# A hybrid decoder block on eight cores: deeper software pipelines, and weights in contiguous slabs

### What does this kernel compute?

```python
def reference(x, positions, ...):
    xn   = rms_norm(x, g_pre_mix)
    proj = xn @ w_in                                  # [q 1024 | k 256 | v 256 | u 1024]
    q, k = rotary(q, positions), rotary(k, positions)
    attn = sliding_window_attention(q, k, v, sinks)   # 16 heads of 64, 4 kv heads, window 128
    y    = s5_ssm(u, a_re, a_im, log_dt, ...)         # 64 groups of 16 channels, 64 complex states each
    z    = gelu(y)
    ssm  = z * sigmoid(z @ w_glu + b_glu)
    mix  = concat([rms_norm(attn, g_attn_out), rms_norm(ssm, g_ssm_out)]) @ w_o
    h    = x + rms_norm(mix, g_post_mix)
    hn   = rms_norm(h, g_pre_ffn)
    ff   = (silu(hn @ w_gate) * (hn @ w_up)) @ w_down # d_ff 5632
    return h + rms_norm(ff, g_post_ffn)
```

### What was edited?

The host now stores `w_in`, `w_glu`, `w_gate`, `w_up` and `w_down` as slabs, so that a weight transfer reads one contiguous run of 8 or 16 KB for each partition. The SSM channels are permuted on the host, so that a tile of u or z is read or written with one DMA of 4 KB runs instead of eight DMAs. The u tiles have three buffers instead of two. In the prologue the SSM constants come before the norms, and the first projections start after four row tiles. In the recurrence `bu` runs two pairs ahead, and rotary results of q have eight buffers. In the GLU stage the sum of squares lags by four steps instead of two, and in both attention stages exponentials and values lag further behind the scores. In the output projection the residual is done in two halves and the second norm comes one step later; the first unit of the feed-forward part and its operand sums start within and around the last steps of the output projection.

The diff, cut to its core:

```diff
@@ -78,13 +78,14 @@
 NORMZ = {}
 for _z in sorted(SC):
     _a = _z
-    while ztime(_a) < ztime(_z) + 12.5:
+    while ztime(_a) < ztime(_z) + 17.5:
         _a += 1
-    AVZ.setdefault(_a, []).append(SC[_z])
+    assert _a not in AVZ
+    AVZ[_a] = [SC[_z]]
 for _z in AVZ:
     for _k in AVZ[_z]:
         if _k % 4 == 3:
-            NORMZ.setdefault(min(_i for _i in (26, 34, 42, 48) if _i >= _z) if _z < 48 else _z, []).append(_k // 4)
+            NORMZ.setdefault(min(_i for _i in (28, 36, 44, 48) if _i > _z) if _z < 47 else _z + 1, []).append(_k // 4)
 ZCONV = {3: 0, 4: 1, 6: 2, 8: 3, 10: 4, 12: 5, 14: 6, 15: 7}
 
...
@@ -202,19 +208,19 @@
     identd = din("ident", [128, 128])
     ctabd = din("ctab", [128, 256])
     gvecs = din("gvecs", [5, D])
-    w_in = din("w_in", [D, 2560])
-    w_glu = din("w_glu", [1024, 1024])
+    w_in = din("w_in", [10, 128, 4096])
+    w_glu = din("w_glu", [2, 128, 4096])
     w_o = din("w_o", [D, D])
-    w_gate = din("w_gate", [D, DFF])
-    w_up = din("w_up", [D, DFF])
-    w_down = din("w_down", [DFF, D])
+    w_gate = din("w_gate", [22, 128, 4096])
+    w_up = din("w_up", [22, 128, 4096])
+    w_down = din("w_down", [44, 128, 2048])
     b2d = din("b2", [128, 2, 512])
     c2d = din("c2", [128, 2, 512])
     out = nc.dram_tensor("out", [L, D], F32, kind="ExternalOutput").ap()
     hscr = dscr("hscr", [L, D], F32)
...
+    uscr = dscr("uscr", [8, 8, 128, 256], BF16)
+    zscr = dscr("zscr", [8, 8, 128, 256], BF16)
     glscr = dscr("glscr", [128, 4, 1024], BF16)
     woscr = dscr("woscr", [8, 128, 2, 2048], BF16)
     xscr = dscr("xscr", [128, 16, 1024], BF16)
...
@@ -246,8 +252,8 @@
         qT = sb("qT", QO, [128, 8, 2048], BF16)
         kT = sb("kT", KVO, [128, 2, 17 * 128], BF16)
         v1 = sb("v1", KVO + 8704, [128, 17, 4, 65], BF16)
-        ws = [sb("ws", WSO + 16 * KB * i, [128, 16, 512], BF16) for i in range(2)]
-        wh = [sb("wh", WSO + 8 * KB * i, [128, 16, 256], BF16) for i in (0, 1, 3)]
+        ws = [sb("ws", WSO + 8 * KB * i, [128, 16, 256], BF16) for i in range(4)]
+        wh = [ws[i] for i in (0, 1, 3)]
         cosT = sb("cosT", CO, [128, 16, 32], F32)
         snT = sb("snT", CO + 2048, [128, 16, 2, 32], F32)
...
@@ -294,8 +300,9 @@
         rA = [sb("rA", RK + 3072 * i + 1024, [128, 256], F32) for i in range(2)]
         rB = [sb("rB", RK + 3072 * i + 2048, [128, 256], F32) for i in range(2)]
         qr = [sb("qr", RK + 6144 + 512 * i, [128, 256], BF16) for i in range(4)]
+        qr8 = [sb("qr8", QO + 16 * KB + 512 * i, [128, 256], BF16) for i in range(8)]
         qr2 = [sb("qr2", RK + 6144 + 1024 * i, [128, 512], BF16) for i in range(2)]
-        uring = [sb("uring", SO + 4096 * i, [128, 8, 256], BF16) for i in range(2)]
+        uring = [sb("uring", o_, [128, 8, 256], BF16) for o_ in (SO, SO + 4096, c1 + 2944 + 4096)]
         tabF = [sb("tabF", SO + 8 * KB + 2048 * i, [128, 2, 256], F32) for i in range(2)]
         tabB = [sb("tabB", SO + 12 * KB + 1536 * i, [128, 3, 256], BF16) for i in range(2)]
...
@@ -438,7 +440,7 @@
                 if i >= 3:
                     te.wait_ge(a_pe, i - 2)
                 for c in range(16):
-                    m = mm(ps[:, i % 3, :], lhsT=ws[h][:, c, blk * 128:(blk + 1) * 128], rhs=xnT[:, c, tb * 512:(tb + 1) * 512],
+                    m = mm(ps[:, i % 3, :], lhsT=ws[2 * h + blk // 2][:, c, blk % 2 * 128:blk % 2 * 128 + 128], rhs=xnT[:, c, tb * 512:(tb + 1) * 512],
                            start=(c == 0), stop=(c == 15))
                 m.then_inc(p_pj, 1)
...
@@ -488,11 +490,11 @@
             def bu(q):
                 b8, g8, q4 = q // 4, 2 * (q % 4), q % 4
                 if q4 == 0:
-                    te.wait_ge(d_ur[b8 % 2], 128 * (b8 // 2 + 1))
+                    te.wait_ge(d_ur[b8 % 3], 16 * (b8 // 3 + 1))
                     te.wait_ge(d_at[b8 % 3], 16 * (b8 // 3 + 1))
                 if q >= 2:
                     te.wait_ge(v_pa, 2 * (q - 1))
-                AT, U = A1Ts[b8 % 3], uring[b8 % 2]
+                AT, U = A1Ts[b8 % 3], uring[b8 % 3]
                 for par in range(2):
                     for ri in range(2):
                         m = mm(ps[64 * par:64 * par + 64, 3 + q % 2, ri * 256:(ri + 1) * 256],
...
@@ -636,10 +638,12 @@
                 if U == 0 or (U == 44 and i < 3):
                     te.wait_ge(v_xc, 10 * blk + ({4: 2, 2: 2, 5: 4, 7: 4, 6: 6, 3: 8, 1: 10}[k] if U == 0 else 10))
                 if p == 0:
-                    te.wait_ge(a_os, 64)
-                elif p < 8:
                     te.wait_ge(v_ad, 96)
                     te.wait_ge(a_ex, 64)
+                elif p in (6, 7):
+                    te.wait_ge(a_os, 57 + p)
+                elif p < 6:
+                    pass
                 elif 308 <= p < 316:
                     te.wait_ge(a_dn, 32)
                 else:
...
@@ -677,30 +681,38 @@
                                            stop=(fc == NFC - 1))
                             m.then_inc(p_dn, 1)
 
-            for tt in range(5):
+            for tt in range(4):
                 x_tile(tt)
-            for n in range(11):
+            for n in range(4):
                 u_group(n)
-                x_tile(5 + n)
-            for n in range(11, 16):
+            for tt in range(4, 8):
+                x_tile(tt)
+            prep(0, 0)
+            for n in range(4, 12):
                 u_group(n)
-            prep(0, 0)
+                x_tile(4 + n)
+            for n in range(12, 16):
+                u_group(n)
             u_group(16)
             u_group(17)
             bu(0)
             u_group(18)
+            bu(1)
             ks = 2
             for S in range(32):
                 rot(S)
-                for i in HALF[2 * S]:
-                    filler(i)
                 if S in PREP_PE:
                     prep(PREP_PE[S], 2 * (S - 1))
                     ks += 2
+                    for i in HALF[2 * S]:
+                        filler(i)
                 if S > 0:
                     ssm_out(S - 1, ks)
-                if S < 31:
-                    bu(S + 1)
+                if S not in PREP_PE:
+                    for i in HALF[2 * S]:
+                        filler(i)
+                if S < 30:
+                    bu(S + 2)
                 for i in HALF[2 * S + 1]:
                     filler(i)
             late_piece(0)
...
@@ -712,16 +724,16 @@
                     late_piece(2 * tt + 1)
                 if tt in ZCONV:
                     zconv(ZCONV[tt])
-            for n in range(34):
+            for n in range(36):
                 z = 16 + n
-                for k in AVZ.get(z, ()) if n < 32 else ():
-                    values(k)
                 if n < 32:
+                    for k in AVZ.get(z, ()):
+                        values(k)
                     glu(n)
-                if n < 32 and z in SC:
-                    scores(SC[z])
-                if n >= 2:
-                    sumsq(n - 2)
+                    if z in SC:
+                        scores(SC[z])
+                if n >= 4:
+                    sumsq(n - 4)
             for S in range(64):
                 for k in AVZ.get(48 + S, ()):
                     values(k)
...
@@ -978,16 +990,25 @@
             def rope_sum(n):
                 ve.wait_ge(v_ra, n + 1)
                 ve.wait_ge(g_rb, 2 * n + 2)
-                if n < 48:
+                m, P = n - 16, (n - 48) // 2
+                if n < 16:
                     qb = qr[n % 4][:, :]
                     if n >= 4:
                         ve.wait_ge(d_qt[n % 4], 16 * (n // 4))
+                elif n < 48:
+                    qb = qr8[m % 8][:, :]
+                    if m == 0:
+                        ve.wait_ge(g_prep, 30)
+                        ve.wait_ge(v_prep, 66)
+                    if m >= 8:
+                        ve.wait_ge(d_qt[m % 8], (64 if m % 8 < 4 else 0) + 16 * (m // 8))
                 else:
-                    qb = qr2[(n // 2) % 2][:, 256 * (n % 2):256 * (n % 2) + 256]
-                    if n < 52:
-                        ve.wait_ge(d_qt[n % 4], 192)
+                    qb = qr2[P % 2][:, 256 * (n % 2):256 * (n % 2) + 256]
+                    if P < 2:
+                        ve.wait_ge(d_qt[0 + 2 * P], 64)
+                        ve.wait_ge(d_qt[1 + 2 * P], 64)
                     else:
-                        ve.wait_ge(d_qp[(n // 2) % 2], 16 * ((n - 48) // 4))
+                        ve.wait_ge(d_qp[P % 2], 16 * (P // 2))
                 if n < 16:
                     i = tt_(out=qb, in0=rA[n % 2][:, :], in1=rB[n % 2][:, :], op=ALU.add)
                 else:
...
@@ -1053,20 +1074,21 @@
                 ve.wait_ge(p_op, S + 1)
                 if S == 0:
                     ve.wait_ge(d_gp, 32)
-                if cb == 0 and tt >= 1:
-                    ve.wait_ge(v_xr, 3 * tt - 1)
+                if cb in (0, 2) and tt >= 1:
+                    ve.wait_ge(v_xr, 4 * tt - 2 + cb // 2)
```

(222 more changed lines are left out.)

194 lines of the change are left out of this document (103 added, 91 removed).

### Where does the old version spend its time?

The page is one execution under the profiler, slowest core; times in us unless marked ns, Lnnn a source line. Parts: engine busy times, 40 slices in busy tenths (PEclk is TensorE's granted clock), DMA queues, the critical chain, the costliest instruction groups (busy, mean ns, idle before and its releaser), DMA issues.

```text
span 2735.7 us, 40744 instructions; the slowest of 8 cores (2720.3 to 2735.7 us)
## 1 busy us (share of the span) xinstructions
PE 2464.0 (90%) x12686; PEld 1203.5 (44%) x12896; DVE 1557.3 (57%) x2436; ACT 806.0 (29%) x1628; POOL 555.7 (20%) x650
## 2 busy tenths in 40 slices
PE   3887889867778878999999999999999999999998
PEld 2434567723333333444444444444444444444443
DVE  4665786456676657777777702004778877720003
ACT  4533433455554542222222200002222222210002
...
GB/s 254 131 102 109 113 77 104 129 112 119 145 169 170 155 188 101 139 87 83 93 87 84 93 176 108 106 104 111 162 169 172 182 92 84 93 116 77 77 77 254
DMA packets 479824, 342.29 MB, mean 125 GB/s; under 512 B 182016, under 2 KB 442496, under 8 KB 470656
## 3 DMA queue, kind: packets, MB, share of 16 engines
q0 software_dynamic: 260944, 173.10, 46.2%
...
## 4 chain that ended last, share of the span: by engine, by line
PE 74%; DVE 8%; issue 6%; DMA 5%; ACT 4%; SPq 1%; POOL 1%; DVEq 0%; ACTq 0%; POOLq 0%
PE ps L650 37%; PE ps L676 22%; PE ps L617 3%; PE ps L441 2%; PE ps L452 2%; PE ps L554 2%; PE ps L463 2%; DMA ws.6_48<-w_in 1%; ACT hn.144_186 L1525 1%; PE ps L588 1%; DVE ast.26_68 L1018 1%; DMA raw.150_192<-w_up 1%; DVE ast.27_69 L1018 1%; DVE xr.140_182 L1069 1%; DVE xr.139_181 L1069 1%
## 5 line engine op out<-in xcount | busy, mean ns | idle before, releaser
L1177 DVE TENSOR_TENSOR hf.236_278<-ps,gpo.191_233 128x512 f32<-128x512 f32 x16 | 11.1, 691 | 252.0 <-ACT junk.146_188 L1574 238.3
L650 PE MATMUL ps<-hnT.145_187,wsm.155_197 128*128 128x512 bf16 x517 | 120.2, 379 | 0.6
L650 PE MATMUL ps<-hnT.145_187,wsm.154_196 128*128 128x512 bf16 x517 | 120.2, 379 | 0.6
L650 PE MATMUL ps<-hnT.145_187,wsm.153_195 128*128 128x512 bf16 x517 | 120.2, 379 | 0.6
L650 PE MATMUL ps<-hnT.145_187,wsm.152_194 128*128 128x512 bf16 x518 | 120.1, 379 | 0.5
L1115 DVE TENSOR_TENSOR wsm.155_197<-raw.151_193 128x1024 bf16<-128x1024 bf16 x110 | 74.7, 682 | 53.2 <-PE ps L676 47.6
L1574 ACT ACTIVATE ps<-ps 128x512 f32<-128x512 f32 x32 | 18.6, 582 | 291.9 <-DVE ev.177_219 L1170 140.6
L1574 ACT ACTIVATE junk.146_188<-ps 128x512 bf16<-128x512 f32 x16 | 9.6, 597 | 257.1 <-PE ps L676 257.1
L1809 POOL DMA_DIRECT2D raw.148_190<-w_gate x22 | 25.3, 1149 | 278.8 <-PE ps L650 210.7
L1115 DVE TENSOR_TENSOR wsm.152_194<-raw.148_190 128x1024 bf16<-128x1024 bf16 x110 | 74.7, 682 | 10.3 <-DMA raw.148_190<-w_gate 10.1
L1115 DVE TENSOR_TENSOR wsm.154_196<-raw.150_192 128x1024 bf16<-128x1024 bf16 x110 | 75.0, 682 | 7.6 <-DMA raw.150_192<-w_up 7.6
...
## 6 DMA issues: line engine op xcount, KB each, us to landing
...
raw.150_192<-w_up POOLq DMA_DIRECT2D x22, 1024.0 KB, 11.2
...
```

What stands on the lines that cost most here:

```text
L650: mi = mm(ps[:, (2 + p) % 8, :], lhsT=lhs[:, c, :], rhs=rhs[:, c, :], start=(c == 0), stop=(c == 7))
```

### How long did it take before?

| what | before |
|---|---|
| median of 3 runs | 2869.6 us (2744.02 to 3107.89) |
| profiled execution, its time / span | 2737.35 us / 2735.7 us |
| TensorE (PE) busy | 2464.0 us (90%) |
| VectorE (DVE) busy | 1557.3 us (57%) |
| ScalarE (ACT) busy | 806.0 us (29%) |
| GpSimd (POOL) busy | 555.7 us (20%) |
| DMA packets | 479824, of them 182016 under 512 B and 442496 under 2 KB |
| bytes moved | 342.29 MB |
| GpSimd's DMA queue (q0), share of 16 engines' span | 46.2% |

### What happened to the run time?

About level: a run takes 0.31% more time than it did.

| what | before | after |
|---|---|---|
| median of 10 runs | 2745.07 us | 2751.86 us |
| ratio after / before, 95% interval | | 1.0031 (1.002 to 1.0041) |
| profiled execution: span of the slowest core | 2735.7 us | 2749.3 us |
| TensorE busy | 2464.0 us | 2494.2 us |
| mean granted clock of TensorE, that core | 0.965 | 0.963 |

The change makes the kernel 0.3% slower, where 3% faster was forecast.

The account below looks back on a forecast made before the run. TensorE was taken to bound the kernel, with its idle time before 1037 us to be won: 20 + 10 + 44 + 14 = 88 us off the profiled 2737.35 us, about 2650 us, 8 times in 10 between 2595 and 2735 us.

Parts of the forecast that it names:

- The prologue: Before the recurrence: 20 us to gain of TensorE's 44.5 us wait for normed rows of x.
- the SSM constants move into time that was idle anyway: Prologue: computing these constants earlier fills idle time; part of the 20 us gain, with no size of its own.
- The output projection: GLU and output stages: half of TensorE's 87.9 us waits for squares, attention division and sum-of-squares bank goes, 44 us.
- the longer lags shorten the blocks that VectorE puts ahead of these waits: GLU and output stages: longer lags and the split residual shorten VectorE's blocks; behind the 44 us gain.
- The clock: Whole kernel: all 88 us are idle time of TensorE, so none of it needs the clock to rise.
- The recurrence: Shorter DMA issues, third u buffer and pair-ahead order give about 10 us, an estimate without a profile row.
- strongest way to the other side: VectorE, running further ahead, holds TensorE in the recurrence; new waits eat later gains; time ends near 2780 us.
- The hand-over: Into the feed-forward part: TensorE's 15.9 us wait for the operand sums goes nearly whole, 14 us.
- the slabs: Feed-forward weights: contiguous slabs cut packets and the DMA share there, not time.
- already arrive in time: Feed-forward part: weight transfers, though made of small packets, come in time, so almost nothing is to be gained there.

### Why was the prediction wrong?

**The outcome.** The forecast was 2650 us, 88 us less than before; measured were 2751.86 us, 0.3% more than the 2745.07 us of the kernel before. The change does hold gains, 50.5 us in three stages by the timelines, but two of its reorderings cost 64.0 us: the new prologue 35.7 us and the later attention divide in the output projection 28.3 us. Both were taken out by runs. With the old order of the prologue put back into the changed kernel it took 2716 to 2720 us; with only the divide put back into its step, 2723.33 us; with both, 2685 to 2687 us. These two are the main cause of the measured outcome: taking them out gives back 66 of the 102 us between forecast and measurement.

**The prologue (forecast 20 us gained, measured 35.7 us lost).** The forecast took 20 us of the 44.5 us that TensorE waits for the normed rows of x. The step that failed was "the SSM constants move into time that was idle anyway". The idle time was TensorE's. The constants run on VectorE and ScalarE, and these are what TensorE was waiting for: the first normed row tile came at 45.2 us and not at 16.3 us. The diff also showed two things that I passed over. The 64 KB identity, which VectorE's first instruction needs, had been moved from behind 1 MB to behind 2 MB in the sync queue, and landed at 26.4 us and not at 11.1 us. And loads of x had been put behind a store that waits for the constants: the DMA engines moved nothing from 85 to 104 us, the load was issued at 109.1 us only, and ScalarE stood 15.6 us for it, until 117.7 us. With the queue's order mended and the engines' order left as it was, the recurrence started 22 us earlier and the kernel took 2730.28 us; the other 15 us went away only with the whole old prologue. And the 20 us were not there to take: with the old order, and the contiguous weights kept, the recurrence starts at 146.4 us, 1.5 us earlier than in the kernel before.

**The output projection (with the GLU stage forecast 44 us gained, measured 10.5 us lost).** The forecast took half of three waits of TensorE, 87.9 us together: 18.8 us for the sum of squares in the GLU stage, and 38.7 us for the squares and 30.4 us for the attention divide in the output projection. The GLU stage is 17.8 us shorter, more than half of its 18.8 us: its other waits for squares, 19.7 us that the forecast had not counted, went too (38.5 us of both kinds fell to 5.8 us, and 13.8 us for the attention exponentials came in their place). No run took that lag alone. In the output projection the step that failed was that the longer lags shorten the blocks that VectorE puts ahead of these waits. Lag was counted as slack everywhere. A lag on a reader of a buffer is slack only for the reader; for the writer it is a longer time until the buffer comes free, and the value banks are one pair. With the divide a step later VectorE sits idle in front of the next output tile while the values that it could divide are ready, and TensorE, done with that tile, waits for the divide: 78.6 us in 26 waits, against 30.4 us in 13. The kernel before with this one move took 2790.64 us against 2751.64 us beside it, its stage 44.7 us longer. So the move is enough for the loss. In the changed kernel, with only the divide put back, the stage took 363.6 us and not 393.3 us, about the 365.0 us of before; why the move costs less there than on the kernel before was not tested.

**The clock.** The forecast said that none of the sum needs the clock. It was nearly half of this loss: on core 1, whose profiles hold all products of the stage, its waits grew by 16 us and its busy time by 13 us for the same products (296.5 to 309.4 us), at a granted clock of 0.93 and then 0.90. Putting the divide back shortened TensorE's waits in the stage by 12 us and its busy time by 17 us, with a granted clock of 0.95: behind a gap of 2.3 or 3.8 us the pair of products that takes 0.59 us takes 1.06 us for a while. The Trainium skill, page "TensorE: Matmul & The Clock Gate", Part 1, says that the slow level is the default and that activity releases it; the rows here agree in that the slow products stand behind the gaps. The prologue pays in the same way: on core 1 its products took 91.4 us at 0.99 before and 99.5 us at 0.90 after, so that about 8 us of that loss are slower products and not waiting.

**The recurrence (forecast 10 us gained, measured 17.3 us).** Right in direction and undersized. With the old prologue the recurrence still took 300.9 us, against 316.3 us before, so it is not a late start being made up. No run separates the third u buffer, the pair-ahead order and the shorter issues. The forecast's strongest way to the other side was that VectorE would hold TensorE in the recurrence and that new waits would eat the gains of the later stages, up to 2780 us. The first half did not happen; the second is what the output projection shows.

**The hand-over (forecast 14 us gained, measured 15.4 us with the feed-forward part), and the slabs (forecast nothing).** The time is right in part by luck, and the split is wrong. The forecast gave it all to the earlier operand sums and said that the contiguous slabs cut packets, not time. On the slowest core 10.3 us come from the hand-over and the first gate and up products (552.4 to 542.1 us), and 5.1 us from a stall in the gate and up products of the second block of 1024 tokens that the kernel before has on two of its cores only (539.2 against 534.1 us). With row-major weights in the changed kernel this part took 1716.9 us on the slowest core, no less than the 1714.5 us of before, with the slabs 1699.1 us; the whole kernel took 2770 to 2784 us. Of these 17.8 us 9.6 are the second block's stall again (543.7 us, on that core alone). The rest lies at the hand-over, which now loads the first weights next to the last attention work: with row-major weights VectorE waits 12.3 us there for the first of them, with the slabs 1.7 us, and TensorE stands 12.5 us for a bank within the output projection. The step that failed was to read "already arrive in time" from the kernel before and carry it to an order that asks for the loads at another moment; and it did not quite hold in the kernel before, where TensorE waited 3.5 us for a weight tile just ahead of the stretch from 1992 us on that the forecast had read.

**What was right.** The waits that were named were the ones the change acts on, and three of four fell to almost nothing. It was wrong to price each by itself: in a stage where two engines wait for each other, one wait that disappears tells only that another comes first. The squares' wait fell by 36 us in the changed kernel and by 31 us in the kernel before with the late divide, and both stages got longer. The idle time to price was that of the stage: 70.2 us of 365 us, and 83.9 us of 393 us after. (The forecast's 73.8 us for it were those of 730 to 1037 us, which hold the 15.9 us of the hand-over.)

**What stays open.** Even with both losses out the kernel gains 50 us against the profile of before (58 us against the times beside it) and not 88. Nearly all of what is missing lies in two terms: the prologue gains about 2 us of 20, and the GLU stage and the output projection 22 us of 44, 18 of them in the GLU stage. With the divide back in its step TensorE still waits 40 us for it, and VectorE's divide waits 48.8 us, 13 times, for GpSimd to have read the one buffer of attention rows. By the code that comes from the attention norm, which the change also moved a step later; neither the norm in its old step nor a second buffer was tried.
